# Scaling before splitting in the branches, earlier steps for last tiles, and a second bank for some turned value tiles

### What is the reference?

```python
def first_block(x, mem, ...):
    z = rms_norm(x, norm_mix[l]) @ w_in[l]
    out_a = spatial_gating(...)
    out_b = dilated_attention(...)
    out_c = nsa_attention(q_c, kv_cmp, kv_slc, kv_win, ...)   # vsl: values of the last two
    x = x + jnp.concatenate([out_a, out_b, out_c], axis=-1) @ w_out[l]
    # cross-attention: keys kx and values vx from mem
    x = x + softmax(q @ k.T) @ v @ xattn_wo[l]
    x = x + jnp.square(jax.nn.relu(rms_norm(x, norm_mlp[l]) @ w_up[l])) @ w_down[l]
    return rms_norm(x, final_norm)

def second_block(x, ...):
    for l in range(2):
        proj = rmsnorm(x, norm_mix[l]) @ w_in[l]
        oa = window_attention(qa, ka, va, a_sink[l], t5_table)
        ob = neighborhood_attention(qb, kb, vb, b_rpb[l])
        oc = axial_global_attention(qc, kc, vc, ...)
        mix = jnp.concatenate([rmsnorm(oa, out_gain_a[l]),
                               rmsnorm(ob, out_gain_b[l]),
                               rmsnorm(oc, out_gain_c[l])], axis=-1)
        x = x + mix @ w_o[l]
        x = x + jnp.square(jax.nn.relu(rmsnorm(x, norm_mlp[l]) @ w_up[l])) @ w_down[l]
    return rmsnorm(x, norm_final)
```

### Which lines change?

Three things change. In a branch, VectorE's scaling of a tile stays at the ninth product, and the split into rounded and remaining part becomes a step of its own, `bsplit`, put at the 14th product. In the first unit of the cross-attention, of each MLP and of the last layer, the deferred steps (square and split of the last residual tiles) are written into the list at the fourth product and not at the ninth. The values of the first block's sparse branch (`vsl`), of the memory (`vx`) and the second value tile of a layer's branch C (`vc2`) are turned in `bP`; `bv`, `vb`, `va` and the first `vc2` stay in `bM`.

```diff
+def vbank(name, i):
+    return "bP" if name in ("vx", "vsl") or name == "vc2" and i else "bM"
...
-    def unit(parts, nk, src, thin=False, stages=(8,), ahead=2):
+    def unit(parts, nk, src, thin=False, stages=(8,), ahead=2, early=False):
...
                 if n == 3:
                     run_all(at3)
+                    if early:
+                        run_deferred()
...
             step("vturn", name, i, j)
-            take("bM", "bM", name, i)
+            take(vbank(name, i), vbank(name, i), name, i)
...
-            give("bM", tick("a_v", name, i))
+            give(vbank(name, i), tick("a_v", name, i))
...
-                      stages=((8,), (8,), (3, 10, 15), (7, 13))[i])
+                      stages=((8,), (8,), (3, 10, 15), (7, 13))[i], early=i == 0)
...
-                last_up = unit([(True, True, ev_up(i))], KT, X2)
+                last_up = unit([(True, True, ev_up(i))], KT, X2, early=hf == 0 and i == 0)
...
+        def branch_split(key, slot):
+            step("bsplit", key, slot)
+            out_tile(slot, key)
...
                 step("branch", key, slot + i)
                 tick("v_branch", *key)
-                out_tile(slot + i, key)
+                late.append(lambda key=key, o=slot + i: branch_split(key, o))
...
-            last_in = unit([(True, True, ev)], KT, X2)
+            last_in = unit([(True, True, ev)], KT, X2, early=l == 1 and t == ORDER2[0])
...
 # TensorE: the turn (ScalarE's copy out of the bank changes in the same way)
-                let_go(w, "bM", name, i)
-                turn(bM[:, 0:P], src[:, 0:P])
-                turn(bM[:, P:T], src[:, P:T]).then_inc(S.t_vturn)
+                b = vbank(name, i[1] if isinstance(i, tuple) else i)
+                let_go(w, b, name, i)
+                turn({"bM": bM, "bP": bP}[b][:, 0:P], src[:, 0:P])
+                turn({"bM": bM, "bP": bP}[b][:, P:T], src[:, P:T]).then_inc(S.t_vturn)
...
 # ScalarE: the rounded part
-                elif kind == "branch":
+                elif kind == "bsplit":
                     k, slot = key
                     w.wait_ge(S.v_branch, at["v_branch", *k])
                     out_tile(slot, k, (qb if k[1] == "B" else qa)[:, k[2], :])
...
 # VectorE: the factor, and the remaining part
                     stt(d, d, gain(G_OUT2 + 16 * l, go), rB[1][:, :], ALU.mult, ALU.mult).then_inc(S.v_branch)
-                    low(slot, d, k)
+                elif kind == "bsplit":
+                    k, slot = key
+                    low(slot, (qb if k[1] == "B" else qa)[:, k[2], :], k)
```

More of the change, by code:

```diff
@@ L1256, in gen @@
                 step("vturn", name, (l, i), j)
-                take("bM", "bM", name, (l, i))
+                take(vbank(name, i), vbank(name, i), name, (l, i))
                 give(("vtm2", j), tick("t_vturn", name, (l, i)))
-                give("bM", tick("a_v", name, (l, i)))
+                give(vbank(name, i), tick("a_v", name, (l, i)))
             spawn(gen())
@@ L2126, in _ @@
                         let_go(w, "bv", i)
-                    copy(place(name, i), bM[:, 0:T].rearrange("p (a b) -> p a b", a=2)).then_inc(S.a_v)
+                    copy(place(name, i), {"bM": bM, "bP": bP}[vbank(name, i[1] if isinstance(i, tuple) else i)][:, 0:T].rearrange("p (a b) -> p a b", a=2)).then_inc(S.a_v)
                 elif kind == "gates":
```

### What does the profiler show before the change?

How to read it: one execution, slowest core, us unless ns; L and a number is a source line. 1 busy time by engine, 2 the same in 40 slices (tenths; PEclk the granted TensorE clock), 3 DMA queues, 4 the chain that set the end, 5 groups by cost and what they waited for, 6 DMA issues and landing times.

```text
span 3344.4 us, 49035 instructions
## 1 busy us (share of the span) xinstructions
PE 3301.0 (99%) x19302; PEld 2866.8 (86%) x19302; DVE 2159.7 (65%) x3009; ACT 1635.3 (49%) x2765; POOL 951.9 (28%) x890
## 2 busy tenths in 40 slices
PE   8999999999999999999999999999999999999998
PEld 7888888888888888788888888888778888888887
DVE  6668577654576657778674567555777765457654
ACT  5456554443444445555443344444655544444443
POOL 2434243210132223346320023212336421013221
PEclk9999999999999999999999999999999999999999
DMA  7545445755555553545555555554454555555554
GB/s 251 193 145 164 164 157 192 233 189 193 185 190 190 195 178 117 174 154 179 187 188 190 190 188 189 189 196 165 137 169 159 183 187 191 187 191 189 190 193 141
DMA packets 187419, 605.52 MB, mean 181 GB/s; under 512 B 36501, under 2 KB 41477, under 8 KB 187190
## 3 DMA queue, kind: packets, MB, share of 16 engines
q1 hardware_dynamic: 187190, 602.39, 54.7%
HBM read 600.08 MB, written 8.00 MB: 182 GB/s over the span
## 4 chain that ended last, share of the span: by engine, by line
PE 89%; DVE 5%; ACT 4%; issue 1%; DMA 0%; POOL 0%; DVEq 0%; POOLq 0%; SPq 0%; ACTq 0%
PE ps L1642 88%; DVE wl L2240 3%; ACT wh L1988 1%; PE ps L1645 1%; ACT sS L2084 1%; DVE sS L2244 1%; ACT tA L1988 0%; ACT sS L2073 0%; DVE den L2382 0%; DVE xr L2240 0%; DMA wt<-in_w_in 0%; DVE x L2248 0%; ACT ua L1988 0%; DVE qa L2248 0%; DVE qb L2248 0%
## 5 line engine op out<-in xcount | busy, mean ns | idle before, releaser
L1642 PE MATMUL ps<-x,wh 128*128 128x512 f32 x4880 | 1733.5, 399 | 13.5 <-DVE x L2248 12.2
L2240 DVE TENSOR_TENSOR wl<-wt,wh 128x1024 fp32r<-128x1024 f32 x1098 | 1468.3, 1369 | 283.4 <-ACT wh L1988 268.7
L1642 PE MATMUL ps<-x,wl 128*128 128x256 f32 x4880 | 1370.1, 281 | 0.0
L1988 ACT ACTIVATE wh<-wt 128x1024 fp32r<-128x1024 f32 x1098 | 1111.2, 1053 | 217.3 <-PE ps L1642 190.1
L1642 PEld LDWEIGHTS ps<-x,wh 128*128 128x128 f32 x4880 | 917.5, 188 | 231.9 <-DVE wl L2240 11.0
L1642 PEld LDWEIGHTS ps<-x,wl 128*128 128x128 f32 x4880 | 925.1, 190 | 0.4
L1642 PE MATMUL ps<-ua,wh 128*128 128x512 f32 (+1 forms) x2432 | 837.8, 390 | 8.9 <-DVE xr L2240 5.1
L2240 DVE TENSOR_TENSOR tB<-ps,tA 128x256 f32<-128x256 f32 x497 | 207.5, 422 | 796.0 <-ACT tA L1988 795.3
L1988 ACT ACTIVATE tA<-ps 128x256 f32<-128x256 f32 x497 | 187.3, 380 | 1055.6 <-PE ps L1642 1050.9
L1642 PE MATMUL ps<-ua,wl 128*128 128x256 f32 x2368 | 664.4, 281 | 0.0
L1642 PEld LDWEIGHTS ps<-ua,wh 128*128 128x128 f32 x2432 | 452.7, 188 | 108.8 <-issue 6.4
(11 more groups left out here) (235 smaller groups left out, 1628.7 us busy)
## 6 DMA issues: line engine op xcount, KB each, us to landing
wt<-in_w_up SPq DMA_DIRECT2D x384, 512.0 KB, 4.1
wt<-in_w_down SPq DMA_DIRECT2D x384, 512.0 KB, 4.6
wt<-in_w_in SPq DMA_DIRECT2D x202, 512.0 KB, 4.4
wt<-in_w_o SPq DMA_DIRECT2D x64, 512.0 KB, 4.4
wt<-in_w_out SPq DMA_DIRECT2D x32, 512.0 KB, 4.3
wt<-in_wkv SPq DMA_DIRECT2D x16, 512.0 KB, 3.9
wt<-in_cw SPq DMA_DIRECT2D x8, 512.0 KB, 5.8
wt<-in_wq SPq DMA_DIRECT2D x8, 512.0 KB, 4.3
```

Of the source, the lines that this page charges most:

```text
L1642: return eng.matmul(o, l, r, start=start, stop=stop, skip_group_check=True)
L1988: return eng.activation(o, i, ACT.Copy, **kw)
L2240: return eng.tensor_tensor(o, a, b, op)
```

### How long did it take before?

| what | value |
|---|---|
| median of three runs | 3344.09 us |
| profiled execution, its own time | 3346.3 us |
| its span in the profile | 3344.4 us |
| TensorE (PE) busy | 3301.0 us (99%) |
| VectorE (DVE) busy | 2159.7 us (65%) |
| ScalarE (ACT) busy | 1635.3 us (49%) |
| GpSimd (POOL) busy | 951.9 us (28%) |
| chain that ended last | PE 89%, DVE 5%, ACT 4%, issue 1% |

### Did it help?

The kernel needs nearly the same time, 0.16% less.

The kernel after took 3338.35 us (median of 20 runs, 3333.38 to 3341.44), the kernel before 3343.19 us (median of 20 runs, 3338.53 to 3347.69). The ratio is 0.9984 with a 95% interval of 0.9978 to 0.9990: 4.84 us less, and between 3.3 and 7.4 us by the interval. The profiled execution took 3337.48 us.

A forecast was written before the change was run, and what follows sets the result against it. The prediction took TensorE to bound the kernel, busy for 3301 of 3344.4 us. Gains of 3.2 + 2.1 = 5.3 us from 3344.1 gave 3338.8, stated as 3339 us, range 3334.5 to 3343.5.

The forecast's parts named there:

- The earlier steps for last tiles: Last tiles' steps moved from a unit's ninth product to its fourth: no engine's queue changes order, so 0 us.
- The branches: VectorE scales two tiles, then subtracts; TensorE's bank-sum waits shrink by 0.73 and about 0.85 us a layer, 3.2 us in two.
- The banks: Value tiles turned in the other bank: TensorE's waits for copies out of the common bank vanish, 2.1 us.
- The wait for the compressed keys' copy: One turn of the first block waits 1.0 us for this copy; in the other bank that should vanish.
- the second value tile of a layer: Its turn waits for the first tile's copy out of the common bank, 1.1 us in two layers; should vanish.
- The memory's tiles: Turns of the memory's value tiles, moved to the other bank: they show no wait, so 0 us.
- The sum of 5.3 us: Total gain forecast on TensorE's own chain: 3.2 us plus 2.1 us.
- The rival: Eight first-branch and memory turns each meet a probabilities' copy, 0.55 us each, branch gain lost: 3348.5 us; slower 0.04.

### Why the prediction held in its time, and where its terms were off

**The main cause** is the order of VectorE's steps in the branches of the second block. Scaling two tiles in a row and subtracting afterwards takes the branches' 16 waits of 0.48 us for ScalarE's rounded part out of VectorE's queue, all but one of 0.15 us (29.2 to 21.6 us in all); the bank sums behind them (VectorE's steps that empty a bank for TensorE) come sooner, and TensorE's waits for them fall from 5.2 to 1.6 us. With this order alone and the old banks the kernel took 3337.38 us against 3340.99 for the kernel before (1.3 to 7.0 us faster by the interval), and TensorE gained 4.45 us in the two branch stretches; with the new banks and the old order it took 3339.80 us, and TensorE gained nothing there. With the tiles paired and the splits still at the ninth product TensorE kept 3.8 us of this; with both steps at the 14th product and one tile after the other, 0.9 us. A smaller part of the order is the variance of branch B, which VectorE now reads ahead of the splits: with pairs but the variance behind the splits, a weight subtraction took 1.58 us and not 1.23, and TensorE's second wait of a layer for a bank sum was 0.54 us and not 0.17. The Trainium skill, "Trainium Architecture — The Big Picture", section "Inside one NeuronCore", says that engines run their own streams and meet only at semaphores; by that a wait inside one queue costs others only through what stands behind it. The trace agrees: with VectorE's 7.6 us of waits gone, TensorE gained only 4.45 us, at the steps that wait for a bank sum or the variance.

**The earlier steps for last tiles were counted as nothing,** because no engine but TensorE has steps in between. That was right: no engine's order of steps differs for them, and TensorE's waits for `x` tiles, which they could have shortened, were 12.2 us before and 13.4 us after. (Two of these waits grew by 0.7 us each; TensorE reached them sooner, by the scatter told at the end.)

**The branches were put at 3.2 us; they gave 4.5 us.** The mechanism was right and the size was off. The prediction priced the two waits of TensorE for a bank sum in each layer, the first at its idle time of 0.73 us and the second at about 0.85 us, the waiting that one pair of tiles takes from VectorE. In layer 0 TensorE came 0.9 us sooner at the first and 1.0 us at the second. The first gave more than its idle time, because the profile counts idle from the modelled end of the matmul before: from start to start the wait cost 0.89 us. The second fell from 1.17 to 0.17 us; with the pairing alone, and the variance behind the splits, it fell only to 0.54, so the rest came with the variance's new place. And 0.4 us a layer came at the products that spread branch B's variance, a place that the prediction did not count at all: TensorE stood still there too (0.42 us from start to start where it was 0.11 afterwards), too short for the profile to print it as a wait.

**The banks were put at 2.1 us; the trace shows 2.7 us in place.** The wait for the compressed keys' copy, 1.02 us, gave 1.19 us; the second value tile of a layer, two waits of 0.56 us, gave 0.73 us each at the turn itself (0.84 and 0.64 us over the 17 us around it, with some scatter). Each gave 0.17 us more than its idle time, for the reason told above. The memory's tiles were counted as nothing, and nothing moved there. As a part of the time this term is not proven: with the new banks alone the kernel's interval runs from 4.7 us faster to 1.3 us slower.

**The sum of 5.3 us stood close to the 4.84 us measured, partly by luck.** Where the change acts, TensorE gains 7.2 us in one pair of traces, so both terms were too small; the median difference is 4.84 us and its interval reaches 7.4 us. Whether some of the 7.2 us is given back in most executions, or the medians only scatter, stays open; the median of the kernel before itself was 3343.19 us in one set of runs and 3340.99 in the other.

**The rival, that value turns would meet probabilities' copies in their new bank,** did not come: none of the ten turns that moved to the new bank has a wait printed in the trace after. The six value turns that do wait there (0.24 to 0.61 us each) are turned in the common bank as before and waited as long before, and TensorE's waits for the copies of probabilities are 2.7 us against 2.6 us.

### What carries over to other kernels?

Where one engine makes a value, a second rounds it and the first goes on with the result, issue two of the first steps before the first of the second: the other engine's work then hides behind the neighbour's, at no cost in instructions. Price a wait of TensorE from the start of one matmul to the start of the next, and not by its printed idle time: here each wait that vanished was worth some 0.17 us more, and one of 0.3 us was not printed at all. And a step that is moved in a plan is worth nothing unless it crosses another step of the same engine: compare the queues first.

### What did the runs show of the hardware that was not expected?

TensorE has two paces at the same full granted clock. The windows 540 to 690 us, in the first up-projection of the first MLP, before and after (us, busy time of PE, PEld, DVE, ACT and POOL with their counts, granted clock, DMA share, GB/s), differ in how many matmuls fit into the same time:

```profile
540.00:690.00 150.00, 150.00 (x851) 130.20 (x850) 103.92 (x136) 72.10 (x107) 40.89 (x29) 1.00 0.68 228
```

```profile
540.00:690.00 150.00, 150.00 (x867) 131.12 (x867) 107.06 (x138) 73.20 (x108) 42.45 (x29) 1.00 0.69 230
```

No idle, clock 1.00, and about 0.353 us for a pair of matmuls (512 and 256 columns) against 0.346 (150 us over half the counts). Each of the three MLPs begins with such an up-projection, in one pace or the other, and the difference is worth 2.9 to 3.3 us a time. In the six traces of this study (before, after and four experiments) the fast pace came in 7 of 18 cases, in none of three before and in one of three after; the rest of each MLP was fast in all. The two paces show in shorter stretches too: behind the last branch wait of layer 0 the kernel after ran fast and the kernel before slow, which won TensorE 1.0 us in 57 us, and a longer wait for an `x` tile (1.04 us against 0.38) took 0.7 us of it back. Three such draws in the MLPs are worth up to some 9 us; the 20 and 23 runs of the kernel before lie 9.2 and 11.8 us apart, so this may be most of their scatter, but only one execution of each kernel was traced. What decides the pace was not found. The Trainium skill, "TensorE: Matmul & The Clock Gate", section "Wait — 56ns, not 53.3ns?", gives columns over 2.4 GHz and some 2.5 ns more for each of a row of matmuls at that clock; for 512 and 256 columns that is an estimate of 0.325 us, below both measured paces. Here every matmul has a weight load of its own (19302 of each), and the measurement decides.

A second scatter lies where the first MLP begins. The windows 514 to 518 us, before and after:

```profile
514.00:518.00 4.00, 3.52 (x21) 2.83 (x21) 3.28 (x6) 2.61 (x4) 0.73 (x1) 1.00 0.60 171
```

```profile
514.00:518.00 4.00, 4.00 (x16) 3.46 (x16) 2.40 (x4) 1.47 (x3) 0.00 (x0) 0.58 0.62 202
```

TensorE stalls for 3.8 us on a residual tile from 500 us on, and around the end of that stall its granted clock falls from the 2.4 GHz level for a while. In the execution before it fell once (0.52 in 505 to 510 us), and behind that TensorE waited 1.58 us for an `x` tile anyway. In the execution after it fell twice (0.79 in 505 to 510 us, and 0.58 here); the second fall hit a working stretch, and 1.5 us of TensorE's lead went there. With the new order and the old banks 1.0 us went there too, in a kernel that is the same as the one before up to there in every queue and every wait, so it is not the change's doing.
